# A hybrid decoder step: pages compressed in pairs, bias rows made inside the projection, the convolution moved to the sample attention

## The diff under test

- Pages. The split of a page set (`split_pages`) writes its parts ordered by pairs of token positions instead of in the order of the ring: for one position, 4 blocks of a page now lie 4 bytes apart and the next group follows after 32 bytes. Two samples are compressed in one call of 192 multiplications of 128 columns, from either of two areas: the `weight_parts` buffers and a new area `spare` made of `E`'s place and `H`'s. `H` moves into a larger arena. The DMAs of seven page sets are issued a third each by SP, ACT and POOL.
- Position bias. It becomes a 17th column of the prompt's call; the call with one column goes.
- Bias rows. PE makes them inside the projection, after chunks 11 to 16 and 18; their TSP buffer is now the area of the squares. `E` is read back after the third pair was compressed. DVE splits the first page set only after the eighth row is in `TSP`.
- Convolution. All of it, LayerNorm included, leaves the stages before the prompt attention. DVE does channel group 0 before it reads the selected scores, groups 1 to 3 after the selected probabilities, and the LayerNorm behind them; PE does its sums before the window's values and between samples 3 and 4 of them.
- Cache copies. The stores of K/V and of the window caches are issued by POOL after `E`'s loads instead of after the projection.

The diff, cut to its core (an engine's waits for its own instructions are left out; the removed lines of the LayerNorm were the added ones with another buffer name):

```diff
...
-    H = sb("normed", [P, 2, DC, T], BF16)
...
-    arena_words = 24784
+    arena_words = 28944
...
-    PEP = at(21100, 2 * CMP).bitcast(BF16).rearrange("p (t v j) -> p t v j", t=2, v=2)
-    SC = at(0, 3, 2, S)
+    KVP = at(22224, 2 * (S + CMP)).bitcast(BF16).rearrange("p (t v n) -> p t v n", t=2, v=2)
+    spare = arena[:, 15632:28944].rearrange("p (u w) -> p u w", u=2)[:, :, 2496:2496 + SLOT].bitcast(BF16)
+    def pair_parts(p):
+        if p % 2:
+            return parts[:, :, :, :].rearrange("p u t n -> p u (t n)")
+        return spare
+    SC = at(24784, 3, 2, S)
...
-    TSP = at(14100, 640)
+    TSP = sq[:, :, :].rearrange("p a b -> p (a b)")[:, 0:640]
...
+    cached = [n for n in direct if stream[n][0] not in ("cmp_w", "cmp")]
...
         if tag in ("cmp", "ksel", "vsel"):
-            queues[n] = 2 if tag == "cmp" else 3
...
+        for h in range(8):
+            pool.wait_ge(sem("toep_row"), due("toep_row"))
+            store(toep_dram[h, 0:P * 641].rearrange("(p n) -> p n", p=P)[:, 0:640], TSP)
+            stored()
+            pool.sem_inc(sem("toep_row_out"), 1)
+        pool.wait_ge(sem("pages_in"), 16)
+        def pool_pages(n, name):
+            s = n % SLOTS
+            pool.wait_ge(sem(f"slot_free{s}"), n // SLOTS)
+            for dst, _, (entry, lo, w) in stream[n][1][2::queues[n]]:
+                number = pool.value_load(pages[0:1, entry:entry + 1], min_val=0, max_val=I["pages"].shape[0] - 1)
+                pool.dma_start(dst(s), I["pages"][bass.ds(number, 1), :, lo:lo + w].rearrange("a p n -> p (a n)")).then_inc(sem(f"{name}{s}"), 16)
+        for n in paged[1:]:
+            pool_pages(n, "cmp_pool")
+        pool.wait_ge(sem("pages_over"), 1)
+        for h in range(8):
+            load(E[:, h, :], toep_dram[h, 127:127 + P * 640].rearrange("(p n) -> p n", p=P)[:, 0:S], "toep_back")
         pool.wait_ge(sem("kv_done"), due("kv_done"))
         store(O["kv"], KV[:, :, :])
...
-        for h in range(8):
-            pool.wait_ge(sem("toep_row"), due("toep_row"))
-            store(toep_dram[h, 0:P * 641].rearrange("(p n) -> p n", p=P)[:, 0:640], TSP)
-            stored()
-            pool.sem_inc(sem("toep_row_out"), 1)
-        for h in range(8):
-            load(E[:, h, :], toep_dram[h, 127:127 + P * 640].rearrange("(p n) -> p n", p=P)[:, 0:S], "toep_back")
...
-        project(H, 19, DC, 4, ["scalar", "scalar"] * 4 + ["scalar"] * 4 + ["vector"] * 6 + ["scalar"], wait_chunks="normed")
+        def toep_rows(c):
+            for h in {11: (0,), 12: (1,), 13: (2,), 14: (3,), 15: (4,), 16: (5,), 18: (6, 7)}.get(c, ()):
+                if h == 0:
+                    pe.wait_ge(sem("toep_in"), 16)
+                pe.wait_ge(sem("scalar_unit_free"), due("scalar_unit_free"))
+                u = take_unit["scalar"]()
+                for lo, w in ((0, 512), (512, 128)):
+                    ins = mm(u[:, lo:lo + w], relx[:, h:h + 1].broadcast_to([33, P]), TOH[:, lo:lo + w],
+                             start=True, stop=True)
+                ins.then_inc(sem("scalar_unit_ready"), 1)
+        project(H, 19, DC, 4, ["scalar", "scalar"] * 4 + ["scalar"] * 4 + ["vector"] * 6 + ["scalar"], wait_chunks="normed", after=toep_rows)
...
         pe.wait_ge(sem("vector_unit_free"), due("vector_unit_free"))
         u = take_unit["vector"]()
-        compress(u, lambda v: slice(v * 16, v * 16 + 16), lambda x, v, j: KVP[:, x, v, j:S:CMP]).then_inc(sem("vector_unit_ready"), 1)
-        for b in range(NB):
-            pe.wait_ge(sem("parts_ready"), due("parts_ready"))
-            pg = parts[:, parts_used[0] % 2, :, :].rearrange("p t (g v c j) -> p t g v c j", g=PAGES, v=2, j=CMP)
-            parts_used[0] += 1
+        compress(u, lambda v: slice(v * 17, v * 17 + 17), lambda x, v, j: KVP[:, x, v, j:S + CMP:CMP]).then_inc(sem("vector_unit_ready"), 1)
+        for p in range(NB // 2):
+            pe.wait_ge(sem("pages_split"), 2 * p + 2)
...
-            compress(u, lambda v: slice(v * 64, v * 64 + 64), lambda x, v, j: pg[:, x, :, v, :, j]).then_inc(sem("vector_unit_ready"), 1)
-            pe.wait_ge(sem("vector_unit_ready"), due("vector_unit_free", 0))
-            pe.sem_inc(sem("parts_free"), 1)
...
+            pg = pair_parts(p).rearrange("p u (t j g v c i) -> p u t j g v c i", t=2, g=PAGES, v=2, c=4, i=2)
+            compress(u, lambda v: slice(v * 128, v * 128 + 128), lambda x, v, j: pg[:, :, x, j // 2, :, v, :, j % 2]).then_inc(sem("vector_unit_ready"), 1)
         pe.wait_ge(sem("scalar_unit_free"), due("scalar_unit_free"))
         u = take_unit["scalar"]()
...
         ins.then_inc(sem("scalar_unit_ready"), 1)
...
             if b % 2:
                 ins.then_inc(sem(f"slot_free{s}"), 1)
+        pe.wait_ge(sem("conv_done"), 1)
+        pe.wait_ge(sem("scalar_unit_free"), due("scalar_unit_free"))
+        u = take_unit["scalar"]()
+        conv_units.append((u, due("scalar_unit_free", 0)))
+        for a in range(2):
+            for c in range(CONV_C):
+                ins = mm(u[:, a * 512:a * 512 + HT], ones[:, :], CV[:, c, a * HT:a * HT + HT], start=(c == 0), stop=(c == CONV_C - 1))
+        ins.then_inc(sem("scalar_unit_ready"), 1)
         s, filled = next_slot("win")
         pe.wait_ge(sem(f"slot_ready{s}"), filled)
         wv = slot_view(s, NB, 4, P)
         for b in range(NB):
+            if b == 4:
+                pe.wait_ge(sem("scalar_unit_free"), due("scalar_unit_free"))
+                u = take_unit["scalar"]()
+                conv_units.append((u, due("scalar_unit_free", 0)))
+                for k in range(CONV_C):
+                    pe.wait_ge(sem("square"), due("square"))
+                    for a in range(2):
+                        ins = mm(u[:, a * 512:a * 512 + HT], ones[:, :], sq[:, k % 2, a * HT:a * HT + HT],
+                                 start=(k == 0), stop=(k == CONV_C - 1))
+                    if k < CONV_C - 1:
+                        ins.then_inc(sem("square_used"), 1)
+                ins.then_inc(sem("scalar_unit_ready"), 1)
             r = slice(8 * b, 8 * b + 8)
             for g in range(4):
                 mm(o[:, r], wv[:, b, g, :], WPT[:, g, r], start=(g == 0), stop=False)
...
-        act.wait_ge(sem("scalar_unit_ready"), due("scalar_unit_ready"))
-        u = next_unit()
-        A(split(GT)[0:24], halves(u)[0:24], ACT.Sigmoid).then_inc(sem("scalar_unit_free"), 1)
-        act.wait_ge(sem("pages_in"), 16)
-        for b in range(1, NB):
-            load_pages()
-        for h in range(8):
+        act.wait_ge(sem("glu_done"), due("glu_done", 2))
+        def toep_row(h):
...
             A(TSP[:, 320:640], u[:, 320:640], ACT.Copy).then_inc(sem("scalar_unit_free"), 1)
             act.sem_inc(sem("toep_row"), 1)
+        for h in range(6):
+            toep_row(h)
+        act.wait_ge(sem("scalar_unit_ready"), due("scalar_unit_ready"))
+        u = next_unit()
+        A(split(GT)[0:24], halves(u)[0:24], ACT.Sigmoid).then_inc(sem("scalar_unit_free"), 1)
+        for h in range(6, 8):
+            toep_row(h)
+        act.wait_ge(sem("pages_in"), 16)
+        for b in range(1, NB):
+            load_pages()
...
         for b in range(2, NB, 2):
             load_pages()
...
+        act.wait_ge(sem("centred_v"), due("centred_v"))
+        squares(CV, kc=CONV_C)
+        act.wait_ge(sem("variance"), due("variance"))
+        A(inv[:, :], inv[:, :], ACT.Sqrt).then_inc(sem("root"), 1)
...
+        for c in range(CONV_C):
+            act.wait_ge(sem("conv_normed"), due("conv_normed"))
+            A(sq[:, c % 2, :], CV[:, c, :], ACT.Sigmoid).then_inc(sem("conv_gate"), 1)
+            act.wait_ge(sem("conv_gate"), sent("conv_gate"))
...
+        def split_pages(b):
+            n, into = paged[b], pair_parts(b // 2)[:, b % 2, :]
+            s = n % SLOTS
+            high, low = [into[:, t * SLOT:(t + 1) * SLOT].rearrange("p (j b i) -> p j b i", j=CMP // 2, i=2) for t in range(2)]
+            high = high.bitcast(F16)
+            page = ring[:, s, :].rearrange("p (b j i) -> p j b i", j=CMP // 2, i=2)
+            dve.wait_ge(sem(f"slot_ready{s}"), landed[n])
+            if b:
+                dve.wait_ge(sem(f"cmp_pool{s}"), due(f"cmp_pool{s}", 16 * len(stream[n][1][2::queues[n]])))
+            V.tensor_scalar(high, page, 65504.0, -65504.0, ALU.min, ALU.max).then_inc(sem("vector_steps"), 1)
+            V.tensor_tensor(low, page, high, ALU.subtract).then_inc(sem("pages_split"), 1)
+            dve.sem_inc(sem(f"slot_free{s}"), 1)
+        dve.wait_ge(sem("toep_row"), 8)
+        dve.wait_ge(sem("parts_free"), splits[0])
+        split_pages(0)
         dve.wait_ge(sem("vector_unit_ready"), due("vector_unit_ready"))
         u = next_unit()
...
+        V.tensor_copy(PEB, u[:, 16:34:17]).then_inc(sem("vector_steps"), 1)
+        def add_position(dst, got, v):
+            ins = V.tensor_scalar(dst, got, PEB[:, v:v + 1], None, ALU.add)
...
-        for b in range(NB):
-            split_weights()
```

(39 more changed lines are left out.)

129 lines of the change are left out of this document (39 added, 90 removed).

## The program it belongs to

```python
u = rms_norm(x, norm_mix[0]) @ w_in_even       # GLU input | 8 queries x64 | 6 K/V parts x2 heads x64 | gates
# mixer A: GLU -> causal depthwise conv (31 taps, 512 channels) -> LayerNorm over channels -> silu
y = conv(xe, w) + b; yn = (y - mean(y)) * rsqrt(var(y) + 1e-5) * g + beta; a_out = silu(yn)
# mixer B: sparse attention: compressed, selected and window branch, gated
def compress_kv(x, pe, w):                     # blocks of 32 tokens become one compressed token
    blk = x.reshape(B, nc, 32, 2, 64) + pe     # prompt: 16 blocks; samples: 8 x 64 blocks from pages
    return einsum('bcjkd,jde->bcke', blk, w)
s = q @ k + rel_bias[rel_bucket(dist)]         # the same bias table for all three branches
x = x + concatenate([a_out, b_out], -1) @ w_out_even
```

## Where the time went without the edit

| quantity | us |
|---|---|
| median of three runs | 3413.37 (3408.49 to 3414.66) |
| the profiled execution's own time | 3419.56 |
| its span in the trace | 3417.9 |
| PE busy / DVE busy / ACT busy in the span | 2790.8 / 1836.0 / 980.9 |
| granted TensorE clock over the span, share of full | 0.834 |
| start of the prompt attention on DVE (L1881) | 435.25 |
| start of the output projection of layer 0 on PE | 875.83 |

### Profiler output for the unedited kernel

The page is one execution under the profiler, slowest core; times in us unless marked ns, Lnnn a source line. Parts: engine busy times, 40 slices in busy tenths (PEclk is TensorE's granted clock), DMA queues, the critical chain, the costliest instruction groups (busy, mean ns, idle before and its releaser), DMA issues. The chain is left out here.

```text
span 3417.9 us, 46592 instructions
## 1 busy us (share of the span) xinstructions
PE 2790.8 (82%) x18929; PEld 2076.9 (61%) x18929; DVE 1836.0 (54%) x2075; ACT 980.9 (29%) x1395; POOL 136.2 (4%) x219
## 2 busy tenths in 40 slices
PE   6889668868787779999777876876948999999993
PEld 4789434427766358888556765664535665666652
DVE  4469344310362144443555556443247988998883
ACT  2000122200022010000222211220027877878771
POOL 1100100021000000000000000000010000000001
PEclk8955555575788889999889988987969999999996
DMA  4553200034261322212321221411437999999982
GB/s 160 132 130 105 80 0 1 0 98 128 86 216 55 138 109 99 99 69 84 115 77 59 96 99 55 149 59 55 167 136 300 378 380 384 389 387 381 380 326 81
DMA packets 158968, 533.63 MB, mean 156 GB/s; under 512 B 15531, under 2 KB 55767, under 8 KB 151137
## 3 DMA queue, kind: packets, MB, share of 16 engines
q1 hardware_dynamic: 123746, 439.19, 34.1%
q0 software_dynamic: 15856, 79.06, 6.8%
q10 hardware_dynamic: 19152, 12.39, 1.5%
HBM read 497.36 MB, written 45.80 MB: 159 GB/s over the span
## 5 line engine op out<-in xcount | busy, mean ns | idle before, releaser
L697 PE MATMUL scalar_unit<-normed,weight_parts 128*128 128x260 bf16 (+1 forms) x4032 | 484.5, 283 | 77.8 <-DVE normed L1735 66.0
L697 PEld LDWEIGHTS scalar_unit<-normed,weight_parts 128*128 128x128 f16 (+1 forms) x4032 | 401.6, 101 | 158.5 <-issue 45.0
L1225 PE MATMUL vector_unit<-weight_parts,arena 128*128 128x512 bf16 (+3 forms) x1536 | 317.9, 364 | 3.7 <-PE scalar_unit L1187 3.0
L697 PE MATMUL vector_unit<-arena,weight_parts 128*128 128x260 bf16 (+1 forms) x2208 | 252.4, 278 | 17.8 <-DVEq L2367 11.9
L1684 DVE TENSOR_TENSOR weight_parts<-stream_ring,weight_parts 128x4096 bf16<-128x4096 f32 (+3 forms) x61 | 255.0, 4181 | 2.1
L697 PEld LDWEIGHTS vector_unit<-arena,weight_parts 128*128 128x128 f16 (+1 forms) x2208 | 219.0, 99 | 50.9 <-DVEq L2367 12.3
L1225 PEld LDWEIGHTS vector_unit<-weight_parts,arena 128*128 128x128 f16 (+1 forms) x1536 | 148.2, 98 | 149.9 <-issue 6.9
L2483 DVE SCALAR_TENSOR_TENSOR weight_parts<-stream_ring,weight_parts 128x2048 f16<-128x2048 f32 (+2 forms) x108 | 204.8, 1940 | 21.6 <-ACT weight_parts L1594 21.3
L697 PE MATMUL vector_unit<-normed,weight_parts 128*128 128x260 bf16 (+1 forms) x1728 | 199.9, 277 | 10.8 <-DVE arena L1804 6.1
L1682 DVE TENSOR_SCALAR weight_parts<-stream_ring 128x4096 f16<-128x4096 f32 (+3 forms) x61 | 132.4, 2171 | 140.2 <-PEq L702 107.2
L697 PEld LDWEIGHTS vector_unit<-normed,weight_parts 128*128 128x128 f16 (+1 forms) x1728 | 170.9, 99 | 35.9 <-DVE arena L1804 6.4
(11 more groups left out here) (473 smaller groups left out, 3889.2 us busy)
## 6 DMA issues: line engine op xcount, KB each, us to landing
stream_ring<-in_expert_w_gu SPq DMA_DIRECT2D x80, 1024.0 KB, 9.1
normed<-in_expert_w_gu SPq DMA_DIRECT2D x48, 1024.0 KB, 9.7
stream_ring<-in_expert_w_dn SPq DMA_DIRECT2D x64, 704.0 KB, 8.3
stream_ring<-in_mem_kv SPq DMA_DIRECT2D x16, 2048.0 KB
arena<-in_expert_w_gu SPq DMA_DIRECT2D x32, 1024.0 KB, 7.9
stream_ring<-in_ffn_w_gu SPq DMA_DIRECT2D x11, 2048.0 KB
arena<-in_expert_w_dn SPq DMA_DIRECT2D x32, 704.0 KB, 9.2
normed<-in_expert_w_dn SPq DMA_DIRECT2D x32, 704.0 KB, 6.3
```

The costliest lines, as they stand in the source:

```text
L697: ins = mm(u[0:cols, a * 512:a * 512 + w], weight if i else weight.bitcast(F16), x.bitcast(F16) if j else x, start=(k == 0 and i + j == 0) ...
L1225: ins = mm(bank, stay if x else stay.bitcast(F16), move.bitcast(F16) if w else move, start=(k == 0 and x + w == 0), stop=(k == kc - 1 and ...
```

## A guess before measuring

It took PE and DVE to tie in the compression, followed by a chain of handoffs. An attention start 174 us earlier and 45 lost in the sample stage gave -129: 3291 profiled, 3284 as median, range 3262 to 3322.

## On the chip

Faster: a run takes 3.5% less time than it did.

The changed kernel takes 3293.84 us (median of 4 runs, 3283.06 to 3299.88) against 3413.39 (4 runs, 3408.49 to 3414.66) on the same chip: a ratio of 0.9649, 95% interval 0.9621 to 0.9677. That is 119.6 us less, where 129 were forecast. The profiled execution took 3299.88 us (span 3298.2) at a mean granted clock of 0.858.

What follows compares the result with a forecast made beforehand.

Steps and rivals of the forecast that it cites:

- Bias rows in the projection: Projection chunks: PE's bias rows partly hide; chunk 18 ends at 162.1, row 7 is in TSP at 168.9.
- Start of the pages: Compression start: first set split 168.9 to 175.6, second set there at 180.9, first pair on PE at 187.6.
- POOL first waits 3.7 us (172.6): Before its five second-set page DMAs, POOL waits 3.7 us for the last bias row, until 172.6.
- Cadence of the pairs: Compression: a pair every 16.1 us, the last ready at 235.9.
- a round is 9.3 + 6.75: Compression: a ring slot's round is 9.3 us to load a set plus 6.75 to split it, bringing two sets.
- no bound: Page loads: 2.1 MB need at least 6.8 us at the DMA rate, so transfers do not limit the cadence.
- PE per pair: Compression: 192 multiplications of 128 columns take 12.4 us at full clock with a slow start; last pair ends at 248.3.
- The rules weighed: PE's column price: 16-byte-line rule gives about one cycle per column; 81 ns issue rule gives 15.6 a pair, 3 us later.
- Relieving either engine alone would give next to nothing: Old compression stage: PE and DVE tie, some 20 us a sample for DVE against PE's 21.34.
- Split in the new order: DVE's page split with the new read pattern: stays 2.29 + 4.42 us; upper end twice both, 13.4.
- Until the attention: After the last pair: sums 0.6, weight split 6.75, transposes and copies 4.2, first scores 1.3; attention starts at 261.
- Convolution in the sample attention: Sample stage: group 0 takes 25.3 us, probabilities 7 late, PE waits 16 for `conv_done`; loss 45 us.

Runs made afterwards that it cites:

- e5_one_port: Changed kernel with the high part of each page split made by a two-operand maximum instead of the two-bound form: 3305.37 us, ratio 0.9682.
- e7_numbers: Changed kernel with each queue reading its page numbers into registers before waiting for the ring slot: 3300.85 us, ratio 0.9653.
- e3_single_calls: Changed kernel with new layout and pairs, but each call over one sample's 64 columns, 384 calls a pair instead of 192: 3301.65 us.
- e2_old_layout: Changed kernel with page parts back in ring order, columns 64 bytes apart, pairs kept: 3391.7 us.
- e10_step8: Changed kernel with a call's neighbouring columns 8 bytes apart instead of 4: 3319.6 us.
- e11_layout_alone: Kernel before the change with only the new page layout (columns 4 bytes apart), one sample a call: 3394.74 us, ratio 0.9939.
- e0_after: The changed kernel itself, unaltered, run again as the reference for the other runs: 3294.27 us, ratio 0.9647.
- e8_step16: Changed kernel with a call's neighbouring columns 16 bytes apart instead of 4: 3418.8 us.
- e4_copies_early: Changed kernel with the K/V stores and window cache copies issued ahead of GpSimd's page transfers: 3327.7 us, ratio 0.976.

## Afterwards

### Why the prediction was right, and where it was not

- **Bias rows in the projection**: right. Row 7 is copied by 169.1 (forecast 168.9) and the split begins at 169.19. The chain of 32 us is gone from behind the compression.
- **Start of the pages**: 187.6 was forecast for the first pair, 191.57 measured. The step "POOL first waits 3.7 us (172.6)" failed: its last store took 2.17 us and not 0.54, beside DVE's L1857, and its first page went out at 175.89, 3.3 us late, of which this issue is 1.6. I priced POOL's issues by rows in which DVE did something else. e5_one_port shows the cause: with the other form of the split the store takes 0.54 and the first page goes out 4.6 us after its start, not 6.4. The Trainium skill has it ("SBUF — State Buffer", "SBUF: two separate sides": while DVE runs a two-port operation GpSimd cannot write its DMA descriptors); I had not weighed it. The trace agrees as far as it goes: beside the form that takes 2.29 us, 0.54 becomes up to 2.6, and the rows name no port. The price was some 3 us at the start; what the stretched issues of the later rounds cost is not separated from the longer split.
- **Cadence of the pairs**: the term "a round is 9.3 + 6.75" was mis-sized. The set takes 10.6 (192.96 to 203.59 in the reference), so with the split 17.4 and not 16.1 a pair; in the profile of the result 17.6, 17.2 and 18.5. I worked the 9.3 out of issue times and called the bytes "no bound", setting the 6.8 us of one set against 9.3. But a round moves two sets, 13.6 us by the same figures, and while the second slot is being filled the two share the engines: they came at 0.9 of the share, and e7_numbers shows that faster issuing changes nothing. This is the largest part of the 12 us by which the attention started late (258.6 for the last pair's end, forecast 248.3): 4.0 from the start, 5.0 from the cadence, 1.3 from PE's 13.74 in place of 12.4.
- **PE per pair**: nearly right in the number (12.4; 12.8 to 13.7), wrong in the reason for the clock, and so in part luck. I gave the clock's rise to 128 columns per weight tile. With 64 columns the clock was 1.00 and a column cost no more (e3_single_calls); with 128 at the old step it stayed at 0.50 (e2_old_layout), 41.8 us a pair. Both the columns' price and the clock came from the step.
- **The rules weighed**: a column 8 bytes from the next cost about twice a dense one, 2.0 cycles against 1.05 (e10_step8). The Trainium skill ("SBUF — State Buffer", "Door 1: The DMA port swizzle") asks for at least two hits on a 16-byte line for full rate, which 8 bytes give; so its rule led to the right sum here, but the measurement does not bear out its account. The Trainium skill's 81 ns for 128 columns ("TensorE: Matmul & The Clock Gate", "Back-to-back issue gap") did not hold either: 58.5 here.
- **"Relieving either engine alone would give next to nothing"**: too strong. It was nearly right for the cadence (1.4 us a sample) and missed the end, where PE's last sample opens the next chain (13.3 us): some 20 us for PE alone (e11_layout_alone).
- **Split in the new order**: unchanged, as taken. **Until the attention**: 14.4 us from the last pair's end, 12.7 forecast.
- **Convolution in the sample attention**: right step by step. Group 0 takes 25.3, after which the copies start at once at 623.40, with PE's scores finished at 618.1, and the probabilities come 7 us later than they did, counted from the attention's end (97.5 against 90.5); PE waits 16.19 for `conv_done` (16), the sums 6.72 (6), the squares 5.35 (5.9), the tail to the parts 22.6 (22.5). Loss 43.1, forecast 45.

In sum: 129 - 12 (late start) - 1.5 (attention) + 1.9 (loss) + 2.1 (all behind) = 119.5, against 119.7 on the profiles.

### What to carry to other kernels

Before pairing calls or sharing weights, look at the distance between a call's neighbouring columns: here it decided the price of a column and which clock was granted, and pairing added nothing. When two engines tie, ask also which of them the next chain hangs on: the last round of that one is won even if the cadence hardly is. And work that is moved out of a full stage belongs where its engine waits anyway, step by step, and not in one piece at the end of another chain: 27 us here.

### What the runs showed of the hardware

The price of a moving column, from windows in which PE did nothing else (PE's busy time / calls / columns, times the granted clock; 2.4 GHz is 1.00). All operands are 16-bit, each call has a weight tile of 128 x 128 of its own, and the step is that between four neighbours:

| step between columns | run | ns a call | clock | cycles a column |
|---|---|---|---|---|
| 4 bytes, 64 columns | e3_single_calls | 29.9 | 1.00 | 1.1 |
| 4 bytes, 128 columns | e0_after, 195 to 205 | 58.5 | 0.96 | 1.05 |
| 8 bytes, 128 | e10_step8 | 108.1 | 0.98 | 2.0 |
| 16 bytes, 128 | e8_step16 | 232.6 | 0.50 | 2.2 |
| 64 bytes, 128 | e2_old_layout | 214.7 | 0.50 | 2.0 |

So between 8 bytes and 16 or 64 the cycles are nearly the same and the granted clock is not; between 4 and 8 it is the other way round. PE was busy all the time in each of the last three. Why one of them was granted 0.98 and the others 0.50 stays open.

Some of GpSimd's page issues beside DVE's one-tensor form at 2.29 us took up to 2.6 us. Beside its two-tensor forms none took over 0.63: 35 in the page stage of e5_one_port, where both halves of the split have such a form, and 70 in the changed kernel's sample stage, most of them beside the convolution's taps (columns as in that experiment):

```profile
L565 POOL DMA_DIRECT2D stream_ring<-in_pages x70: 535/535/627, 560.7 to 675.6; - x70
```

The prompt attention took between 249 and 262 us in kernels that differ only ahead of it, and it was shorter where the granted clock of its stretch was higher: 261.8 us at 0.57 (542.9 - 281.1 in e5_one_port), 255.0 at 0.60 (528.8 - 273.8 in e7_numbers), 251.2 at 0.60 (558.8 - 307.6 in e4_copies_early), 249.2 at 0.63 (620.2 - 371.0 in e2_old_layout). DVE and ACT were busy 106 and 66 us in all four. So a gain of a few us has to be read from its own stage.
